# A four-layer block on one core: 32 unused bytes in front of the normalised activations in SBUF

## The edit

One unused tensor of 8 float32 (32 bytes in each partition) is declared between `w_lo` and `xs`. `raw`, `w_hi` and `w_lo` stay where they are; `xs` and every buffer declared after it, the big area with `inner`, `latent`, `y_abc` and `merged` included, lie 32 bytes further up. No instruction is added or taken away.

```diff
         raw = sb("raw", [P, SLOTS, UNIT])
         w_hi = sb("w_hi", [P, SLOTS, UNIT], F32R)
         w_lo = sb("w_lo", [P, SLOTS, UNIT], F32R)
+        sb("xs_offset", [P, 8])
         xs = sb("xs", [P, ND, 2 * T], F32R)
         val = sb("val", [P, 4, T])
         act = sb("act", [P, 4, T])
```

## The program it belongs to

```python
def first_block(...):
    for i in range(DEPTH):                       # 2 layers
        h = rmsnorm(x, g_pre[i])
        uz = jnp.einsum('bsd,de->bse', h, w_in[i])
        ...
        y = y * jax.nn.silu(z)
        o = jnp.einsum('bse,ed->bsd', y, w_out[i])
        x = x + rmsnorm(o, g_post[i])
        gate = jax.nn.sigmoid(jnp.einsum('bsd,de->bse', rmsnorm(x, g_ple_in[i]), w_ple_gate[i]))
        ...

def hybrid_layer(x, ...):                        # 2 layers
    h = rms_norm(x, norm_g)
    proj = h @ w_in
    ...
    merged = (g[:, :, 0] * (y_a @ w_branch[0])
              + g[:, :, 1] * (y_b @ w_branch[1])
              + g[:, :, 2] * (y_c @ w_branch[2]))
    return x + merged @ w_out
```

## Where the time went without the edit

| what | value |
|---|---|
| time, median of 3 runs | 3590.96 us (3584.87 to 3598.76) |
| the profiled execution's own time | 3591.09 us |
| its span | 3589.3 us |
| TensorE busy (matmul) | 3488.4 us, 97% of the span |
| VectorE / ScalarE / GpSimd busy | 65% / 46% / 22% |
| granted TensorE clock, mean | 0.983 |
| read from memory | 610.71 MB, 171 GB/s over the span |

### Its profile

One profiled execution on the slowest core, in us unless ns is written; L12 is line 12 of the kernel. 1 busy time (PEld: TensorE's weight loads), 2 busy tenths in 40 slices (PEclk: granted clock), 3 DMA queues, 4 the chain that ended last, 5 costly groups with the idle time before them and its releaser, 6 DMA issues.

```text
span 3589.3 us, 67572 instructions
## 1 busy us (share of the span) xinstructions
PE 3488.4 (97%) x28820; PEld 3467.5 (97%) x28820; DVE 2320.8 (65%) x3030; ACT 1664.7 (46%) x2090; POOL 806.4 (22%) x844
## 2 busy tenths in 40 slices
PE   8999999989999999998899999999998999999999
PEld 8999999989999999898899999999998999999999
DVE  7766754668878745666767755555547767655554
ACT  4334444553378645544444444444444444444443
POOL 3831210113356400202413200000004323100000
PEclk9999999999999999999999999999998999999999
DMA  6555565445555654554343455555553434555555
GB/s 209 183 183 185 184 215 197 144 147 200 183 171 182 215 192 155 170 166 150 119 151 132 145 190 183 188 187 190 174 169 125 151 129 143 171 184 188 186 188 177
DMA packets 168780, 619.31 MB, mean 173 GB/s; under 512 B 18720, under 2 KB 19360, under 8 KB 168096
## 3 DMA queue, kind: packets, MB, share of 16 engines
q1 hardware_dynamic: 165888, 602.23, 50.0%
q10 hardware_dynamic: 2592, 12.75, 1.0%
HBM read 610.71 MB, written 4.19 MB: 171 GB/s over the span
## 4 chain that ended last, share of the span: by engine, by line
PE 87%; DVE 6%; ACT 3%; POOL 2%; issue 2%; DMA 0%; ACTq 0%; POOLq 0%; SPq 0%; DVEq 0%
PE banks L488 25%; PE banks L494 25%; PE banks L489 25%; PE pm L494 1%; PE pm L488 1%; PE pm L489 1%; DVE w_lo L1162 1%; ACT w_hi L812 1%; POOL win L1829 1%; PE pm L578 1%; PE ms_bank L517 1%; DVE wide L1184 1%; PE pm L535 1%; DVE wide L1183 1%; PE pm L536 0%
## 5 line engine op out<-in xcount | busy, mean ns | idle before, releaser
L1162 DVE TENSOR_TENSOR w_lo<-raw,w_hi 128x1024 fp32r<-128x1024 f32 x1144 | 1479.8, 1298 | 978.6 <-ACT w_hi L812 955.6
L812 ACT ACTIVATE w_hi<-raw 128x1024 fp32r<-128x1024 f32 x1144 | 1202.5, 1056 | 1116.0 <-PE banks L494 1052.4
L488 PE MATMUL banks<-xs,w_hi 128*128 128x256 f32 x5344 | 1334.6, 287 | 6.0 <-DVE gated L1523 5.0
L489 PE MATMUL banks<-xs,w_hi 128*128 128x256 f32 x5344 | 1323.0, 285 | 0.0
L488 PEld LDWEIGHTS banks<-xs,w_hi 128*128 128x128 f32 x5344 | 1033.9, 193 | 7.5 <-DVE gated L1523 5.4
L489 PEld LDWEIGHTS banks<-xs,w_hi 128*128 128x128 f32 x5344 | 1034.8, 194 | 0.5
L494 PE MATMUL banks<-xs,w_lo 128*128 128x256 f32 x5344 | 759.2, 284 | 5.9 <-DVE w_lo L1162 5.9
L494 PEld LDWEIGHTS banks<-xs,w_lo 128*128 128x128 f32 x5344 | 696.5, 193 | 6.3 <-DVE w_lo L1162 6.3
L488 PE MATMUL banks<-inner,w_hi 128*128 128x256 f32 x1408 | 334.0, 278 | 6.2 <-POOL inner L1769 3.9
L489 PE MATMUL banks<-inner,w_hi 128*128 128x256 f32 x1408 | 333.5, 278 | 0.0
L488 PEld LDWEIGHTS banks<-inner,w_hi 128*128 128x128 f32 x1408 | 266.9, 190 | 6.6 <-POOL inner L1769 4.1
(11 more groups left out here) (302 smaller groups left out, 4656.1 us busy)
## 6 DMA issues: line engine op xcount, KB each, us to landing
raw<-weights SPq DMA_DIRECT2D x1144, 512.0 KB, 3.3
wide<-x_in ACTq DMA_DIRECT2D x4, 512.0 KB, 8.8
wide<-x_in ACTq DMA_DIRECT2D x1, 2048.0 KB, 7.9
x_scratch<-wide ACTq DMA_DIRECT2D x1, 2048.0 KB, 9.3
wide<-x_scratch ACTq DMA_DIRECT2D x1, 2048.0 KB, 7.8
out_x<-wide SPq DMA_DIRECT2D x3, 512.0 KB, 6.3
w_st<-w_s ACTq DMA_DIRECT2D x2, 512.0 KB, 5.0
b_st<-b_s ACTq DMA_DIRECT2D x2, 512.0 KB, 6.8
```

What stands on the lines that cost most here:

```text
L488: nc.tensor.matmul(bank, w_hi[:, slot, w], x[:, 0:T], start=(k + t == 0), stop=False)
L489: nc.tensor.matmul(bank, w_hi[:, slot, w], x[:, T:2 * T], start=False, stop=False)
L812: nc.scalar.activation(w_hi[:, slot, :], raw[:, slot, :], ACT.Copy).then_inc(hi_done, 1)
L1162: nc.vector.tensor_tensor(w_lo[:, slot, :], raw[:, slot, :], w_hi[:, slot, :].bitcast(F32), ALU.subtract).then_inc(lo_done, 1)
```

## On the chip

About level: a run takes 0.38% less time than it did.

The changed kernel takes 3576.17 us (median of 8 runs, 3574.98 to 3585.49) against 3589.9 us before (median of 8, 3584.87 to 3601.22). The ratio is 0.9962, with a 95% interval of 0.9951 to 0.9973: 13.7 us or 0.38% faster, where 3475 us was forecast. The profiled execution is the longest of the eight (3585.49 us, span 3583.7 us), so its span shows only 5.6 us of it.

A forecast was written before the change was run, and what follows sets the result against it. TensorE, 97% busy, was taken to bound the kernel. From 3591 us, 120 us less on xs gives 3471 us; with a few us possibly lost to waits, 3475 us was predicted, range 3435 to 3600.

The forecast's parts named there:

- TensorE bounds the kernel, and only its pace can move the time: Whole kernel: TensorE is 97% busy with 87% of the chain; no instruction changes, so only the stream's pace moves time.
- The waits on the weight split: VectorE and ScalarE must keep the shorter pace; a few us of the gain may turn into waits.
- The pace goes by the distance between moving read and weight read, not by the address: Matmul stream: weight and moving reads collide when in the same phase modulo 512 bytes, costing xs 6.4 ns per matmul.
- the case in which the place in SBUF and not the phase makes the difference: Moving operands: place in SBUF sets the pace, so nothing moves, 3591 us; chance of same 0.18.
- If any offset frees the reads, xs goes to 113.6 ns and the rest stay: 18720 xs matmuls: each 6.4 ns shorter, 120 us less, 3471 us; the 8736 others unchanged.
- The milder case of the prediction: All moving operands: cost falls evenly with distance, both kinds about 116.8 ns; xs gives 60 us, others take 28, 3559 us.
- The way to the other side: Moving operands: all miss a 64-byte boundary, xs stays at 120 ns, others rise to it, 56 us more, 3647 us; chance slower 0.20.

## Looking back

### Why the prediction was wrong in size and right in direction

**The main cause.** The stream of matmuls sets the time, and its pace depends on how far, within a few hundred bytes, the moving operand lies from the weights in the SBUF partition. "In phase" here means a whole multiple of 512 bytes away from `w_hi` and `w_lo`. The change moved two kinds of moving operands against the weights at once. `xs`, read by 18720 of the 27456 weight matmuls, went from in phase to 32 bytes beyond it and from 119.8 to 116.8 ns between starts, 48.5 us less in the profiled executions. `inner`, `latent`, `y_abc` and `merged`, the moving operands that lie behind `xs`, read by 8736, went from 64 to 32 bytes short of it and from 113.8 to 118.5 ns, 43.3 us more. Moved alone, `xs` made the kernel 41 us faster (ratio 0.9885), and the rest alone made it 31 us slower (1.0088); the whole is 13.7 us faster (0.9962), of which about 3 us go with the granted clock (0.9843 in the mean of its executions against 0.9831) by an estimate from executions at an equal clock of 0.984, whose spans differ by 10 us.

**TensorE bounds the kernel, and only its pace can move the time: right.** It holds 87% of the chain before and after, and the sum of the distances between starts gives -5.7 us where the two spans differ by 5.6 us. The waits on the weight split, named as a possible loss, stayed small (7.7 us before, 9.0 us after).

**The pace goes by the distance between moving read and weight read, not by the address: right, as far as it goes.** With 32 bytes in front of all buffers, weights too, the time was that of before (1.0003), and so were the paces but for one stretch of 658 matmuls. That also refutes the case in which the place in SBUF and not the phase makes the difference. With `w_lo` alone moved by 32 bytes, the matmuls of `inner` with `w_lo` went from 113.3 to 120.4 ns, and those with `w_hi` stayed at 114.3 ns. What the prediction did not have is that one distance can have two paces (below). The page "SBUF — State Buffer" of the Trainium skill, section "Who interferes with whom", lists two read ports of TensorE, moving operand and weight load, as independent. The run with `w_lo` moved differs: the moving data lay at the same phase, and the pace changed by 7 ns. What in the memory makes the two meet (a bank, an arbiter) no run here shows.

**"If any offset frees the reads, xs goes to 113.6 ns and the rest stay", worth 120 us: wrong, and this is the step that failed.** Two paces from two distances, 0 and -64 bytes, were read as "collision" and "free". Neither half holds. 32 bytes beyond the phase gives 116.8 ns, and `xs` moved by 64 bytes runs at 117.6 ns in the mean, 35 us gained in all; of its matmuls few had 113.3 ns, 455 in the longest stretch. And 32 bytes short of the phase is worse than 64 bytes short, so the others did not stay. The gain forecast for `xs` was 120 us and is 48.5; the change forecast for the others was nothing and is a loss of 43.3 us. The direction came out right because the gain is the larger of two nearly equal parts, of which the forecast had one.

**The milder case of the prediction, a cost that falls evenly with the distance, 3559 us: nearer, and wrong in one half.** It had both parts, a gain for `xs` and a loss for the others, and gave 116.8 ns for both kinds. `xs` has exactly that in the mean. The others have 118.5 ns: 32 bytes short of the phase costs more than 32 bytes beyond it. With the measured paces, `xs` gains 18720 x 3.0 ns = 56 us and the others lose 8736 x 4.7 ns = 41 us, so 15 us in place of the 32 forecast there, near the measured 13.7 us. The measured time lies in the stated range of 3435 to 3600 us, but the gain is an eighth of the forecast one.

**The way to the other side, all moving operands missing a 64-byte boundary, 3647 us: refuted.** With everything moved by 32 bytes, no start of the weights or the moving data is at its old place relative to a 64-byte boundary, and the time is the same. In the changed kernel `xs` did not stay at 120 ns as this case has it. Its other half, a rise of the others by 56 us, came near the measured 43.3 us, but through their distance from the weights.

**What stays open.** The pace in unbroken stretches by distance, as the runs have it; where two values stand with "or", both occurred, the first one more often (for -96 it is the mean within the groups of `w_lo` matmuls):

```
distance of the moving operand
from the weights' phase, bytes    pace, ns          seen in
  0                               119.6 to 120.0    xs; before, all moved, rest moved alone
+32                               116.7 or 117.8    xs; changed kernel, xs moved alone
+64                               117.8 or 113.3    xs moved by 64; inner with 128 in front (y_abc, merged: 117.8)
+128                              118.7 or 120.0    xs with 128 in front
-32                               118.3 or 120.0    inner, changed kernel; all four at 118.3 with the rest moved alone
-64                               113.3 or 117.8    inner, latent; merged 113.3, where nothing or xs was moved
-96                               120.3             inner and merged with w_lo, w_lo moved alone (y_abc there: 117.0)
```

No simple rule, even or repeating every 128 bytes, fits it. The same instructions at the same distance have two paces at five of the seven distances. With `xs` moved alone, whole stretches of `inner` ran at 117.8 ns that run at 113.3 ns before, which took back 16 us; with all buffers moved one stretch of 658 matmuls did so, though no distance had changed. In the kernel before, part of `latent` runs at 117.8 ns. The pace holds for hundreds of matmuls until the stream is broken. That the order of events at the last break chooses it is a guess; how often each execution falls in which was not measured, as each kernel has one trace. So a gap of a few us between two placements can be a matter of which pace a trace happened to have, and the distance alone does not forecast a kernel's time.

### What to carry to other kernels

When a stream of weight load and matmul pairs sets the time, read the distance between starts by moving operand: two operands of the same shape at the same clock and different paces can differ by where they lie alone. A pad that moves one buffer moves all behind it, so pad behind as well and judge each operand by itself, by its unbroken stretches, since one placement can have two paces; here `xs` alone gained three times what the change as made did (41 against 13.7 us). Two points of a curve give neither its best place nor its shape: the price of an offset has to be run.

### What the runs showed of the hardware

- 256-column fp32r matmuls, each with its own 128-column weight load, ran at a granted clock of 1.00 with anything from 113.3 to 120.4 ns between starts, a span of 6%, by where the moving data lay against the weights and by which of two paces had set in; instructions and shapes were the same. The page "TensorE: Matmul & The Clock Gate" of the Trainium skill, section "Back-to-back issue gap", gives 262 cycles at 2.4 GHz for 256 columns, an estimate of 109.2 ns for one matmul by itself, and says that in a stream of pairs both operations set the spacing. The traces agree that the weight load has its part: with `w_lo` alone moved, the matmuls of `inner` with `w_lo` went from 113.3 to 120.4 ns, and no steady stretch of these pairs came below 113.3 ns.
- The pace can lock: 113.3 or 117.8 ns for the same instructions at the same distance, held through unbroken stretches of up to 1536 matmuls at 113.3 ns and 1449 at 117.8 ns. Other distances have such pairs too, as 118.3 and 120.0 ns in the changed kernel.
- The address as such cost nothing for 32 bytes: with all buffers that much further up the ratio is 1.0003 (0.9994 to 1.0012).
